# Loading the norms' weights first and turning the mixer's parameter rows after three weight tiles

### What is the reference?

```python
def rmsnorm(x, g):
    y = xf * lax.rsqrt(jnp.mean(xf * xf, axis=-1, keepdims=True) + EPS)
    return y * g

def rglru_mixer(h, w_in, conv_w, conv_b, w_rg, b_rg, w_ig, b_ig, lam, w_out):
    u = h @ w_in
    gate_br, x_br = u[..., :D_RNN], u[..., D_RNN:]
    xp = jnp.pad(x_br, ((0, 0), (CONV_WIDTH - 1, 0), (0, 0)))
    xc = conv_b + xp[:, 0:S, :] * conv_w[0]
    for k in range(1, CONV_WIDTH):
        xc = xc + xp[:, k:k + S, :] * conv_w[k]
    ...  # r, i: sigmoids of block products of xc, with b_rg and b_ig
    log_a = -LRU_C * r * jax.nn.softplus(-lam)
    ...  # a scan over the tokens, times gelu(gate_br), @ w_out

h = x
hn = rmsnorm(h, mix_pre[0])
mix = rglru_mixer(hn, ...)
h = h + rmsnorm(mix, mix_post[0])
```

### Which lines change?

The five loads of the norms' weights are issued ahead of x and have a semaphore of their own, and TensorE waits for those five alone before it turns `g_rows`. `r_rows` is turned, into another bank, when the first three weight tiles are through, and TensorE then waits for VectorE's copy of it. VectorE's first operations on the decay parameter `lam` move behind the eighth chunk, in front of the chain of parameters; ScalarE's exponential of it moves behind its loop over the chunks.

```diff
@@ semaphores
+        gains_landed = sem("gains_landed")
+        rnn_ready = sem("rnn_ready")
@@ SyncE
+            for row, v in ((G_MIX_PRE, mix_pre), (G_MIX_POST, mix_post), (G_FFN_PRE, ffn_pre), (G_FFN_POST, ffn_post)):
+                sp.dma_start(g_rows[row:row + 16, :], v.rearrange("l (c p) -> (l c) p", p=P)).then_inc(gains_landed, 16)
+            sp.dma_start(g_rows[G_KV:G_ROWS, :], kv_norm.rearrange("(c p) -> c p", p=P)).then_inc(gains_landed, 16)
             for c in range(TC):
                 sp.dma_start(x_tok[:, c, :], x[0, c * P:(c + 1) * P, :]).then_inc(x_landed[c], 16)
-            for row, v in ((G_MIX_PRE, mix_pre), (G_MIX_POST, mix_post), (G_FFN_PRE, ffn_pre), (G_FFN_POST, ffn_post)):
-                sp.dma_start(g_rows[row:row + 16, :], v.rearrange("l (c p) -> (l c) p", p=P)).then_inc(params_landed, 16)
-            sp.dma_start(g_rows[G_KV:G_ROWS, :], kv_norm.rearrange("(c p) -> c p", p=P)).then_inc(params_landed, 16)
             sp.dma_start(r_rows[0:48, :], a_conv_w[0].rearrange("w (c p) -> (w c) p", p=P)).then_inc(params_landed, 16)
@@ ScalarE
-            act.wait_ge(lam_abs, 1)
-            nc.scalar.activation(sp_t[:, 1, :], sp_t[:, 0, :], ACT.Exp, scale=-1.0).then_inc(lam_exp, 1)
             act.wait_ge(gains_ready, 1)
             for k in range(DC):
...
                 if k == 3:
                     split_hi(3, 3, 3, 1, W_COLS)
+            act.wait_ge(lam_abs, 1)
+            nc.scalar.activation(sp_t[:, 1, :], sp_t[:, 0, :], ACT.Exp, scale=-1.0).then_inc(lam_exp, 1)
             act.wait_ge(params_ready, 1)
@@ VectorE
-            dve.wait_ge(rows_ready, 2)
-            v.tensor_copy(gains[:, :], banks[0][:, 0:G_ROWS])
-            v.tensor_copy(rnn[:, :], banks[1][:, 0:R_ROWS]).then_inc(gains_ready, 1)
+            dve.wait_ge(rows_ready, 1)
+            v.tensor_copy(gains[:, :], banks[0][:, 0:G_ROWS]).then_inc(gains_ready, 1)
             dve.wait_ge(gains_ready, 1)
-            lam = rnn[:, R_LAM:R_LAM + RC]
-
-            v.tensor_scalar(sp_t[:, 3, :], lam, -1.0, 0.0, ALU.mult, ALU.max)
-            then(v.tensor_scalar(sp_t[:, 2, :], lam, -1.0, None, ALU.mult))
-            v.tensor_tensor(sp_t[:, 0, :], sp_t[:, 2, :], lam, ALU.max).then_inc(lam_abs, 1)
+
+            def rnn_parameters():
+
+                dve.wait_ge(rows_ready, 2)
+                v.tensor_copy(rnn[:, :], banks[3][:, 0:R_ROWS]).then_inc(rnn_ready, 1)
+                dve.wait_ge(rnn_ready, 1)
+                lam = rnn[:, R_LAM:R_LAM + RC]
+
+                v.tensor_scalar(sp_t[:, 3, :], lam, -1.0, 0.0, ALU.mult, ALU.max)
+                then(v.tensor_scalar(sp_t[:, 2, :], lam, -1.0, None, ALU.mult))
+                v.tensor_tensor(sp_t[:, 0, :], sp_t[:, 2, :], lam, ALU.max).then_inc(lam_abs, 1)
...
                 if k == DC - 1:
+                    rnn_parameters()
                     parameters()
@@ TensorE
-            pe.wait_ge(params_landed, 16 * 11)
+            pe.wait_ge(gains_landed, 16 * 5)
             nc.tensor.transpose(banks[0][:, 0:G_ROWS], g_rows[0:G_ROWS, :], ident[0:G_ROWS, 0:G_ROWS]).then_inc(rows_ready, 1)
-            nc.tensor.transpose(banks[1][:, 0:R_ROWS], r_rows[0:R_ROWS, :], ident[0:R_ROWS, 0:R_ROWS]).then_inc(rows_ready, 1)
             for c in range(TC):
                 pe.wait_ge(x_landed[c], 16)
...
+            pe.wait_ge(params_landed, 16 * 6)
+            nc.tensor.transpose(banks[3][:, 0:R_ROWS], r_rows[0:R_ROWS, :], ident[0:R_ROWS, 0:R_ROWS]).then_inc(rows_ready, 1)
+            pe.wait_ge(rnn_ready, 1)
             for p in range(3, 6):
                 xg_tile(0, p, "mix" if p == 3 else None)
```

More of the change, by code:

```diff
@@ L846, in parameters @@
                 v.tensor_scalar(sp4[:, :], sp_t[:, 0, :], -4.0, None, ALU.mult)
-                dve.wait_ge(params_landed, 16 * 11)
+                dve.wait_ge(params_landed, 16 * 6)
                 for j in range(TC):
```

### Where does the old version spend its time?

How to read it: one execution, slowest core, us unless ns; L and a number is a source line. 1 busy time by engine, 2 the same in 40 slices (tenths; PEclk the granted TensorE clock), 3 DMA queues, 4 the chain that set the end, 5 groups by cost and what they waited for, 6 DMA issues and landing times.

```text
span 1298.1 us, 15034 instructions
## 1 busy us (share of the span) xinstructions
PE 1203.2 (93%) x5257; PEld 961.3 (74%) x5257; DVE 690.2 (53%) x998; ACT 505.4 (39%) x856; POOL 128.8 (10%) x105
## 2 busy tenths in 40 slices
PE   5898997897999999999996899997999999999997
PEld 4786776685788888888873677676788888888885
DVE  3867877637644444432228688734754444442223
ACT  5365374434422222222225367734433322222322
POOL 3122422302000000000003122000200000000000
PEclk9998998898999999999998899598999999999997
DMA  5222212232233333233342211022143333223312
GB/s 174 74 73 67 65 54 73 62 114 65 82 96 97 97 97 97 73 96 93 89 103 49 50 34 47 19 65 65 33 130 97 97 97 97 83 77 95 96 55 65
DMA packets 211427, 103.46 MB, mean 80 GB/s; under 512 B 24344, under 2 KB 210880, under 8 KB 211392
## 3 DMA queue, kind: packets, MB, share of 16 engines
q1 hardware_dynamic: 211392, 103.00, 28.0%
HBM read 100.89 MB, written 2.10 MB: 79 GB/s over the span
## 4 chain that ended last, share of the span: by engine, by line
PE 75%; DVE 15%; ACT 5%; issue 3%; POOL 1%; SPq 0%; DMA 0%; DVEq 0%; ACTq 0%; POOLq 0%
PE bank L1170 24%; PE bank L1172 23%; PE bank L1171 23%; DVE h L982 2%; DVE mix L974 1%; DVE w_lo L792 1%; DVE x_lo L802 1%; PE o_ps L1170 1%; DVE xc L913 1%; DVE t_u L885 1%; PE o_ps L1195 1%; DVE t_i L891 1%; DVE scratch L887 1%; PE bank L1409 1%; DVE xkv_lo L802 1%
## 5 line engine op out<-in xcount | busy, mean ns | idle before, releaser
L1170 PE MATMUL bank<-x_hi,w_hi 128*128 128x512 f32 x952 | 380.5, 400 | 20.0 <-DVE x_lo L802 12.4
L1172 PE MATMUL bank<-x_hi,w_lo 128*128 128x512 f32 x952 | 374.4, 393 | 0.0
L1171 PE MATMUL bank<-x_lo,w_hi 128*128 128x512 f32 x952 | 374.1, 393 | 0.0
L792 DVE TENSOR_TENSOR w_lo<-raw,w_hi 128x1024 fp32r<-128x1024 f32 (+2 forms) x204 | 227.9, 1120 | 240.5 <-ACT w_hi L472 234.9
L472 ACT CAST w_hi<-raw 128x1024 fp32r<-128x1024 f32 (+2 forms) x212 | 199.8, 946 | 206.6 <-PE bank L1172 206.6
L1170 PEld LDWEIGHTS bank<-x_hi,w_hi 128*128 128x128 f32 x952 | 180.8, 190 | 67.5 <-DVE x_lo L802 17.5
L1172 PEld LDWEIGHTS bank<-x_hi,w_lo 128*128 128x128 f32 x952 | 180.7, 190 | 38.4
L1171 PEld LDWEIGHTS bank<-x_lo,w_hi 128*128 128x128 f32 x952 | 181.0, 190 | 37.1 <-issue 1.0
L1170 PE MATMUL bank<-hid_hi,w_hi 128*128 128x512 f32 x352 | 139.1, 395 | 0.0
L1172 PE MATMUL bank<-hid_hi,w_lo 128*128 128x512 f32 x352 | 139.0, 395 | 0.0
L1171 PE MATMUL bank<-hid_lo,w_hi 128*128 128x512 f32 x352 | 139.0, 395 | 0.0
(11 more groups left out here) (191 smaller groups left out, 1457.2 us busy)
## 6 DMA issues: line engine op xcount, KB each, us to landing
raw<-in_ffn_w_gu SPq DMA_DIRECT2D x88, 512.0 KB, 3.7
raw<-in_a_w_in SPq DMA_DIRECT2D x24, 512.0 KB, 5.1
raw<-in_ffn_w_down SPq DMA_DIRECT2D x32, 384.0 KB, 3.2
raw<-in_ffn_w_down SPq DMA_DIRECT2D x32, 320.0 KB, 3.2
raw<-in_a_w_out SPq DMA_DIRECT2D x16, 384.0 KB, 3.2
raw<-in_b_w_q SPq DMA_DIRECT2D x16, 256.0 KB, 3.3
raw<-in_b_w_o SPq DMA_DIRECT2D x16, 256.0 KB, 3.9
x_tok<-in_x SPq DMA_DIRECT2D x4, 512.0 KB, 5.2
```

The lines of the kernel that those rows point to most:

```text
L792: v.tensor_tensor(w_lo[:, slot, 0:cols], raw[:, raw_slot, 0:cols], w_hi[:, slot, 0:cols].bitcast(F32), ALU.subtract).then_inc(w_lo_ready, 1)
L1170: nc.tensor.matmul(ps, hi_w, hi_x, start=first, stop=False)
L1171: nc.tensor.matmul(ps, hi_w, lo_x, start=False, stop=False)
L1172: return nc.tensor.matmul(ps, lo_w, hi_x, start=False, stop=final)
```

### What were the times without the change?

| | |
|---|---|
| time, median of 3 runs | 1301.07 us (1298.3 to 1301.53) |
| span of the profiled execution | 1298.1 us (its own time is among the 3 runs) |
| TensorE busy with matmuls | 1203.2 us, 93% |
| VectorE busy | 690.2 us, 53% |
| ScalarE busy | 505.4 us, 39% |
| GpSimd busy | 128.8 us, 10% |
| chain that ended last | TensorE 75%, VectorE 15%, ScalarE 5%, issue 3% |
| mean DMA rate over the span | 80 GB/s |

### What happened to the run time?

The edit hardly moved the run time (+0.36%).

| | before | after |
|---|---|---|
| median, 7 runs each | 1301.07 us (1297.68 to 1302.10) | 1304.35 us (1301.58 to 1307.21) |
| ratio | | 1.0036, 95% interval 1.0021 to 1.0052 |
| span of the profiled execution | 1298.1 us | 1305.3 us |

The change makes the kernel slower: by 3.3 us between the medians, by 4.7 us by the ratio (0.0036 x 1300). The profiled execution of after is the slowest of its seven (1307.21 us), so its span overstates the rise; it also has the lowest mean granted clock of TensorE among them (0.949, against 0.956 to 0.959 in the other six). What it shows well is the first 60 us, where the two programs differ.

The account below looks back on a forecast made before the run. Behind the first three weight tiles VectorE's serial parameter chain was taken to bound the kernel, up to the spread. A loss of 4.3 us less a 1.4 us gain left 2.9: 1301.07 + 2.9 = 1304.0 us, between 1300.0 and 1307.5.

Parts of the forecast that it names:

- The loss: Ahead of the parameter chain: the later turn and the steps behind it start the chain at about 39.3 instead of 35.05, 4.3 us later.
- The gain at the front: Before the first weight tiles: norms' weights loaded first, x down at about 10.8, ScalarE's first copy of x 1.4 us earlier.
- so the copy starts at about 11.6: 1.4 us gained, carried through the eight steps: ScalarE's first copy of x, at 13.04 before: 0.8 us after x lands at about 10.8, the gain kept over all chunks.
- nothing behind gives it back: Behind the spread of the norm's factors: convolution and next weight splits follow it, so about 2.9 us of lateness reaches the end.
- The strongest way to end not slower: At the front: x ready sooner, first copy at about 8.8, a gain of 4.2 us paying for the chain; 1301.1 us.
- the other way, to about 1307 us: A table load of 1.3 us before the moved exponential and a lower clock after the new stall give about 1307.

### Why was the prediction right, and which term of it was wrong?

**The main cause is the late turn.** Turning the mixer's parameter rows behind the first three weight tiles puts VectorE's copy of them, three small operations, the exponential and the whole chain of parameters behind TensorE's last matmul of these tiles. Before, the chain began 2.5 us ahead of that matmul, and the matmuls of the fourth weight tile covered the rest of it; now it begins 1.54 us behind it. From that matmul to the spread of the norm's factors it took 4.91 us before and takes 8.96 after, so 4.05 us more (in the six kernels with a trace 4.90 to 4.92 with an early turn and 8.94 to 8.96 with a late one, whatever the loads), and TensorE's wait ahead of the spread grew from 0.17 to 3.54 us. With the turn, the copy and the three operations moved early, behind the first chunks of x, and the loads left as changed, the kernel took 1301.34 us, 0.05% over before (interval -0.05% to 0.15%), against 0.36% with the late turn. With the old loads and the late turn alone it took 1302.71 us, 0.15% over before (0.05% to 0.24%); there the front was 1.23 us ahead of the kernel before, so that the spread was 2.81 us late.

**The loss was predicted at 4.3 us and measured at 4.05.** This step held: the forecast took the start of the turn from the last matmul of the three tiles and the steps in front of the chain (about 1.5 us) from what the same steps had taken before. That put the chain's first operation 1.75 us behind the start of that matmul (39.3 against 37.55); the trace has 1.54 us (40.24 against 38.70).

**The gain at the front was predicted at 1.4 us and was a loss of 1.15 us at the last matmul of the three tiles.** The forecast had the norms' weights out of the way early, x down at about 10.8 and ScalarE's first copy of x soon behind it. The step that failed was "so the copy starts at about 11.6: 1.4 us gained, carried through the eight steps", the eight being the chunks of x. Three things stood against it:
- x was down at 11.3 rather than 10.8. Two sizes were off here, in opposite ways: x was issued by 4.78 and not by 5.6, but its last load, which the first turn waits for, took 6.94 us from 4.35 to its landing, where 5.2 us, the median of the four, had been put in.
- The first copy had a table load of 1.28 us in front of it, since the exponential in front of which the table had been loaded at 0.88 had moved away. The first copy was at 13.90. But with a small exponential put first, so that the table was loaded early, the first copy came at 12.98 and the second at 18.98 instead of 19.04: the load did not set the second copy.
- What was on the path was left out of the sum: between the first and the second copy ScalarE splits three weight tiles, and these are queued behind x. With x issued at 3.00 instead of 0.74, they land later, and ScalarE waited 0.45 us for the third (1.2 us for two of them with the table loaded early), where before it waited for none. By this, a copy at 11.6 would have met the same wait, only longer. The second copy went from 17.62 to 19.04, and the last matmul of the three tiles went from 37.55 to 38.70.

**The number came out right all the same (1304.0 us forecast, 1304.35 measured), and so close a hit is luck:** two errors pull against each other, and the seven executions reach from 1301.58 to 1307.21. Front and turn together put the spread 5.2 us late, not 2.9, in the profiled execution; the spread itself ran at half clock there, which made it 6.1 us at `xp`, the convolution's first operation. Against this stands that "nothing behind gives it back" was too strong: in four of the five profiled executions less was left at the end of the span than at `xp`. How late they were against the profiled execution of before, in us:

| kernel | at `xp` | at the end |
|---|---|---|
| the change | 6.14 | 7.2 |
| the change, table loaded early | 6.39 | 5.4 |
| the old loads, late turn alone | 2.81 | 0.0 |
| the change, turn moved early | 0.98 | -0.4 |
| the change, turn moved and table loaded early | 1.13 | -0.2 |

Part of what was given back is TensorE's clock. `xp` and a later operation of the same name, first before, then with the old loads and the late turn alone:

```profile
76.80 0.69 DVE L909 TENSOR_TENSOR xp<-bank,rstd 128x512 f32<-128x512 f32 x1 [1.45 <-PE bank L1172]
```

```profile
47.05 0.69 DVE L917 TENSOR_TENSOR xp<-bank,rstd 128x512 f32<-128x512 f32 x1 [1.84 <-ACT rstd L497]
78.23 0.69 DVE L917 TENSOR_TENSOR xp<-bank,rstd 128x512 f32<-128x512 f32 x1 [1.42 <-PE bank L1180]
```

So 2.81 us late (`xp` was at 44.24 before) has become 1.43. In between, TensorE waits 3.4 us for a weight split in both, and behind that wait its clock fell before and not here. Busy time by stretch, before and then the late turn alone, the clock in the third column from the end:

```profile
48.00:52.00 4.00, 2.94 (x7) 2.39 (x8) 3.89 (x5) 1.47 (x2) 1.54 (x1) 0.58 0.43 127
100.00:130.00 30.00, 24.68 (x96) 19.74 (x95) 20.61 (x24) 17.36 (x24) 5.60 (x4) 0.89 0.17 47
```

```profile
48.00:52.00 4.00, 0.58 (x4) 0.16 (x3) 3.89 (x6) 1.28 (x2) 0.58 (x1) 1.00 0.00 0
100.00:130.00 30.00, 24.65 (x102) 19.95 (x101) 21.97 (x25) 16.22 (x22) 6.91 (x5) 0.94 0.24 62
```

The mean clock is 1.00 instead of 0.58 in the first stretch and 0.94 instead of 0.89 in the second, that is, less time at the lower of its two levels (1.2 GHz against 2.4). At 139.37, against 138.33 before, the lateness was 1.04 us; where the rest of it went was not followed. This is one execution of each kernel, and that of the late turn alone is the fastest of its twelve.

Over all executions the clock does not explain the rise: the mean granted clock was 0.956 in the seven of the changed kernel and 0.955 in 34 of the kernel before. It does go with the scatter among the executions of one kernel: over the 34, a clock lower by 0.001 goes with a time longer by about 0.4 us (an estimate, from a straight line through them).

**The strongest way to end not slower**, x ready at once so that the copy starts at 8.8, did not come near: no profiled execution had the first copy before 11.96. Of the other way, to about 1307 us, the table load did not come in front of the moved exponential (that ran at 40.00, as soon as VectorE's third small operation was done) but in front of the first copy; the lower clock behind the new stall was there in the profiled execution, which took 1307.21 us.

**Not shown:** that the third weight tile's landing accounts for all of the 1.15 us, as no run issued the weight tiles earlier; and how many microseconds the clock behind the new stall costs on average, as only one execution of each kernel has a trace.

### What carries over to other kernels?

Moving small work to a later place because it is needed only there pays only if its consumers have slack behind that place: follow the chain that starts from it (here a turn of 0.25 us in front of 7.4 us of small operations, one behind the other) to the first wait of the busy engine. A small load put ahead of a big one in the same queue delays all that is queued behind, not only the next: price the last transfer that the stage needs, not the first.

### What did the runs show of the hardware?

- ScalarE's table load came at once, at 0.88 us, in the kernel before, whose first ScalarE operation stood behind a single wait, and again so with a small exponential behind a single wait put first (0.87 and 0.88). In the changed kernel, whose first operation stood behind two waits, it came only when TensorE had turned x (12.60). What decides this was not tested further. The load took 1.28 us each time. The Trainium skill, "ScalarE: Activation LUTs", section "What ACT_TABLE_LOAD costs", gives 1283 ns for the load, and the trace agrees; the drain that it adds, about 1380 ns, does not show here: the copy starts at 13.90, 0.02 us behind the load's end. Nor does it show at a switch between two operations: in the kernel before one ends at 79.76, the load runs from 79.77, and the next starts at 81.07.
- After the same idle time of TensorE (3.5 us) the two matmuls of the spread took 2.08 us in the changed kernel, 2.07 with the table loaded early, and 1.12 with the old loads and the late turn alone. The granted clock from 47 to 50 us was 0.50 and 0.54 in the first two, the lower level of 1.2 GHz, and in the third, whose spread starts at 45.27, it was 1.00 from 45 to 48. So one stall of one length is answered with either level; what decides was not settled.
- Five loads of 36 KB in all, issued one after the other, kept the DMA at 17 GB/s or less for the first 4 us, where it had moved 383 from 2 to 4 us with x in front. The cost lay in the issue of each (0.37 to 0.42 us), not in the bytes: x's four loads, of 512 KB each, took 1.78 us to issue, 0.45 each.
